# Adding x to the expert accumulators on TensorE, and a second norm that reads them tile by tile

## The chip, the cores and the metric

The kernel runs on one core of a Trainium2 chip. The metric is the time of one execution on the device in microseconds (us), lower is better. TensorE (PE) multiplies matrices into PSUM, VectorE (DVE) and ScalarE (ACT) read PSUM and SBUF, GpSimd (POOL) works on SBUF, and SyncE (SP) issues nearly all of the DMAs. Each engine runs its own program in order, and the programs meet at semaphores.

## What is computed

The input is 256 tokens of 1024 float32 values. Two layers follow one another. In each, a token mixer adds its output to x and a first norm is taken; then a mixture of 64 experts, 8 per token, and one shared expert add theirs, and a second norm is taken. The change touches the last two lines of a layer:

```python
ALPHA = (2 * DEPTH) ** 0.25
def layer_norm(x, g, b):
    mu = x.mean(-1); var = ((x - mu) ** 2).mean(-1)
    return (x - mu) * rsqrt(var + LN_EPS) * g + b
for l in range(DEPTH):                      # DEPTH = 2
    m = token_mixer(x, ...)
    x = layer_norm(ALPHA * x + m, ln1_g[l], ln1_b[l])
    f = moe_ffn(x, ...)                     # shared(x) + sum of 8 experts, each times its gate weight
    x = layer_norm(ALPHA * x + f, ln2_g[l], ln2_b[l])
```

## The kernel before

**Layout.** x_tok holds x in float32: 128 tokens on the partitions, two token tiles t, 1024 values each in natural order. For the experts a copy of x in two parts, xs_hi and xs_lo (a rounded value and the rest), is made by ACT and POOL. It isn't in natural order: value q*8+k of a token stands at place k*128+q of its tile, so that eight contiguous blocks of 128 can be loaded as the stationary operand of the gather.

**Expert stage.** Experts are taken in 16 groups of four ("quads") with 64 slots each. For a quad PE does: the gather (`gather`, L697: 32 matmuls of 256 columns from xs_lo and xs_hi by a pick matrix), the products with the first two weight matrices (`up`, L715: two calls, 64 records), the products with the third (`down_half`, L725: 32 records) for the quad before, and `add` (L749): 16 matmuls of 512 columns that scatter the results y of the quad before back to the tokens. These go into four PSUM banks that are held for the whole stage: bank 2*t + half for token tile t and left or right half of the 1024 values. The first matmuls into these banks are those of the shared expert (`shared_down`, L681), between the first quad's products and its transposes (`turn`, L735 and L740).

**Order and queues.** The order on every engine is written by hand. On PE, the first gather follows the second product of the shared expert (`shared_up(1, 1)`, L654) at once. y is written by DVE in two parts (y_hi by ACT L972, y_lo by DVE L1484). Weights arrive in four slots of 4 MB; SP issues each load after PE has signalled that the slot's last use is over (y_ps, up_done).

**End of a layer.** After the last `down_half`, PE adds y of four pieces i (X = i // 2 is the pair of experts, half = i % 2): `add(i)` for both tiles. After i = 2 the left halves are complete (added[0]), after i = 3 the right ones (added[1]). DVE then takes for each half two `x * ALPHA + bank` (L1532) and two bn_stats (L1536), then in `norm` two bn_aggr (L1171), one square root on ACT for both tiles (L1006), and for each tile two passes over 1024 values (L1176 and L1181). In the last layer SP sends each tile to the output when it is done; in the first one PE transposes each tile (`turn_x`, L519), ACT and DVE split the result into xs_hi and xs_lo (L814, L1188), and the mixer of the second layer begins (L461).

Of the kernel before, what the change touches and what calls it, by code (L numbers as in the profile page):

```python
# [23 lines left out]
R32 = mybir.dt.float32r  # L24
# [98 lines left out]
def trunk(nc, x, positions, tables, w_in, gate_b, w_branch, w_out, pool_w, pool_scale, rg_conv_w, rg_conv_b,  # L123
          rg_wa, rg_ba, rg_wx, rg_bx, rg_lambda, ln1_g, ln1_b, router_w, router_bias, exp_w1, exp_w3, exp_w2,
          sh_w1, sh_w3, sh_w2, ln2_g, ln2_b, out):
    with ExitStack() as ctx:
# [25 lines left out]
        eps = keep("eps", [2])  # L152
# [132 lines left out]
        ln, ln_sd = sig("ln", 23, 3), sig("ln_sd", 3)  # L285
        xt2_ps, xt2_dve, xt2_act, tok_hi, tok_lo = sig("xt2_ps", 4), sig("xt2_dve", 2), sig("xt2_act", 2), sig("tok_hi", 2), sig("tok_lo", 2)
        logit_ps, sig_t, biased_t, sc_tok_ps = sig("logit_ps", 1, 1), sig("sig_t", 1), sig("biased_t", 1), sig("sc_tok_ps", 1)
        route, rank_ps = sig("route", 46), sig("rank_ps", 1)
# [12 lines left out]
        added = [plain("added_left"), plain("added_right")]  # L301
# [20 lines left out]
        def _(sp):  # L322
# [17 lines left out]
            with sp.Fori(0, DEPTH) as l:  # L340
# [6 lines left out]
                sp.wait_ge(start_dve, 3)  # L347
# [103 lines left out]
            for t in range(T):  # L451
                sp.wait_ge(ln.sem, ln(DEPTH, 2 * t - 2))
                sp.dma_start(out[0, t * P:(t + 1) * P, :], x_tok[:, t]).then_inc(out_sem, 16)
# [4 lines left out]
        def _(pe):  # L458
# [71 lines left out]
            with pe.Fori(0, DEPTH) as l:  # L530
                turn_x(l, xt_ps, (-2, 0))
# [141 lines left out]
                shared_up(1, 1).then_inc(sh_ps.sem, 1)  # L673
                def shared_down():

                    pe.wait_ge(sh2_in.sem, sh2_in(l, 16))
                    pe.wait_ge(sh_h.sem, sh_h(l, 2))
                    for t in range(T):
                        for half in range(2):
                            for j in range(2):  # L680
                                nc.tensor.matmul(bank[2 * t + half][:, :], shared_h[:, j, t * P:(t + 1) * P],  # L681
                                                 shw2[:, j, half * 512:(half + 1) * 512], start=j == 0, stop=False, skip_group_check=True)
# [61 lines left out]
                def add(i):  # L744

                    X, half = i // 2, i % 2
                    for t in range(T):
# [28 lines left out]

                wait_alone(pe, tok_lo, l, 2)
                b_first = pe.snap(fours)
# [33 lines left out]
        def _(act):  # L812
# [18 lines left out]
            with act.Fori(0, DEPTH) as l:  # L831

                act.wait_ge(start_dve, 2)
# [171 lines left out]
                act.wait_ge(ln.sem, ln(l, 18))  # L1005
                nc.scalar.activation(sd[:], mv[:, :, 1], ACT.Sqrt, bias=eps[:, 0:1]).then_inc(ln_sd.sem, 1)  # L1006
# [80 lines left out]
        def _(dve):  # L1087
# [16 lines left out]
            v_.memset(eps[:, 1:2], GN_EPS).then_inc(start_dve, 1)  # L1104
            v_.memset(rows[:], 0.0).then_inc(start_dve, 1)
# [44 lines left out]
            prologue()  # L1150

# [15 lines left out]
            def norm(l):  # L1167

                wait_alone(dve, ln, l, 16)
                for t in range(T):  # L1170
                    v_.bn_aggr(mv[:, t], stats[:, t, 0:2].rearrange("p a b -> p (a b)")).then_inc(ln.sem, 1)  # L1171
                dve.wait_ge(ln_in.sem, ln_in(l, 64))
                dve.wait_ge(ln.sem, ln(l, 18))
                for t in range(T):

                    v_.scalar_tensor_tensor(x_tok[:, t], x_tok[:, t], mv[:, t, 0:1], lnp2[:, 0], ALU.subtract, ALU.mult).then_inc(ln.sem, 1)  # L1176
                    if t == 0:
                        dve.wait_ge(ln_sd.sem, ln_sd(l, 3))
                        v_.reciprocal(sd[:], sd[:]).then_inc(ln.sem, 1)
                    dve.wait_ge(ln.sem, ln(l, 20 + 2 * t))  # L1180
                    v_.scalar_tensor_tensor(x_tok[:, t], x_tok[:, t], sd[:, t:t + 1], lnp2[:, 1], ALU.mult, ALU.add).then_inc(ln.sem, 1)  # L1181
# [3 lines left out]
            with dve.Fori(0, DEPTH) as l:  # L1185
# [255 lines left out]
                for t in range(T):  # L1441
                    v_.tensor_scalar(weight[:, t], weight[:, t], den[:, t:t + 1], ROUTED_SCALE, ALU.mult, ALU.mult).then_inc(route.sem, 1)
# [25 lines left out]
                v_.tensor_tensor(shared_t, bank[2][:, :], shared_sg, ALU.mult).then_inc(sh_h.sem, 1)  # L1468
# [91 lines left out]
```

## Time and profile before

| what | us |
|---|---|
| median of 3 runs | 1509.08 (1508.49 to 1509.78) |
| the profiled execution, its own time | 1511.47 |
| its span in the trace | 1509.7 |
| PE busy | 1450.8 (96%) |
| DVE busy | 631.4 (42%) |
| ACT busy | 428.4 (28%) |
| POOL busy | 264.9 (18%) |

Times in a trace count from the start of the span. The profiled execution is 2.4 us above the median, and its own time holds 1.8 us that lie outside its span. A PE record of a matmul lasts longer than the distance to the next one, since matmuls are pipelined: what one costs is read from start to start. In the views below a row names the line, the engine and the operation, then what is written and read (for a matmul the moving operand, then the stationary one). PEld is the loading of the stationary operand, which overlaps the matmuls. A product of two float32 operands stands there as two records.

### The profile page before, as it was taken

The numbers are of one execution on the slowest core, as the hardware profiler recorded it, in microseconds if no ns is written. First come the engines' busy times: TensorE is split into PE (matmuls) and PEld (weight loads), VectorE is DVE, ScalarE is ACT, GpSimd is POOL, SyncE is SP. The second block draws the span as 40 slices with busy tenths as digits, with TensorE's granted clock in tenths as the row PEclk, the third lists the DMA queues.
The fourth block names the chain that finished last, engine by engine and source line by source line (L and its number), as shares of the span: only waits on it lengthen the run. The fifth ranks groups of instructions, "written<-read, shape, count | busy, mean of one in ns | idle before, by whom it ended". The sixth has DMA issues, their size and how long they took to land.

```text
span 1509.7 us, 22501 instructions
## 1 busy us (share of the span) xinstructions
PE 1450.8 (96%) x8538; PEld 940.8 (62%) x8538; DVE 631.4 (42%) x938; ACT 428.4 (28%) x612; POOL 264.9 (18%) x173
## 2 busy tenths in 40 slices
PE   5999999999999999999989999989999999999996
PEld 5998997554454455445479899965455445445543
DVE  5886645332223223222369775462223222322324
ACT  3465543021112112111243655521112111211211
POOL 2662442100000000000046434410000000000000
PEclk9999999999999999999989999999999999999998
DMA  7656675689999999999676567648999999999993
GB/s 243 228 170 209 217 258 223 265 353 420 420 421 421 421 421 421 421 420 419 244 229 203 179 198 240 220 195 334 399 420 419 421 421 421 421 421 420 421 419 124
DMA packets 132659, 495.93 MB, mean 329 GB/s; under 512 B 7160, under 2 KB 76136, under 8 KB 82920
## 3 DMA queue, kind: packets, MB, share of 16 engines
q1 hardware_dynamic: 131256, 494.03, 83.4%
q8 instruction: 44, 0.72, 0.2%
q0 software_dynamic: 144, 0.79, 0.1%
q10 hardware_dynamic: 1184, 0.14, 0.1%
q14 instruction: 31, 0.25, 0.1%
HBM read 493.88 MB, written 1.05 MB: 328 GB/s over the span
## 4 chain that ended last, share of the span: by engine, by line
PE 90%; DVE 5%; issue 2%; ACT 1%; DMA 0%; DVEq 0%; ACTq 0%
PE bank L715 29%; PE bank L725 15%; PE bank L697 8%; PE bank L749 8%; PE bank L461 8%; PE bank L462 8%; PE bank L463 8%; PE bank L654 1%; PE bank L681 1%; PE bank L735 1%; DVE recip_u L1273 1%; PE bank L740 1%; PE bank L648 1%; ACT whi L814 1%; DMA lam<-in_rg_lambda_dram 0%
## 5 line engine op out<-in xcount | busy, mean ns | idle before, releaser
L715 PE MATMUL bank<-weights,xg 128*64 128x512 f32 x2048 | 445.0, 592 | 0.0
L715 PEld LDWEIGHTS bank<-weights,xg 128*64 128x64 f32 x2048 | 146.9, 137 | 291.5 <-issue 291.2
L461 PE MATMUL bank<-xs_hi,wlo 128*128 128x256 f32 x768 | 220.1, 287 | 15.2 <-DVE xs_lo L1188 13.0
L318 POOL TENSOR_TENSOR wlo<-raw,whi 128x1024 fp32r<-128x1024 f32 x72 | 179.3, 2491 | 277.8 <-ACT whi L814 277.2
L725 PE MATMUL bank<-weights,m_ht 128*64 128x512 f32 x1024 | 227.2, 595 | 0.7 <-ACT m_ht L968 0.7
L462 PE MATMUL bank<-xs_lo,whi 128*128 128x256 f32 x768 | 216.2, 282 | 0.0
L463 PE MATMUL bank<-xs_hi,whi 128*128 128x256 f32 x768 | 216.1, 281 | 0.0
L814 ACT ACTIVATE whi<-raw 128x1024 fp32r<-128x1024 f32 x144 | 150.6, 1059 | 166.4 <-PE bank L463 125.9
L1080 POOL TENSOR_TENSOR pick_w<-pick,weight 128x256 f32<-128x256 f32 x64 | 37.9, 613 | 854.6 <-PE bank L740 838.0
L1489 DVE TENSOR_TENSOR m_t<-bank,m_sg 128x256 f32<-128x256 f32 x64 | 27.2, 425 | 354.3 <-ACT m_sg L964 354.3
L1484 DVE SCALAR_TENSOR_TENSOR y_lo<-bank,slot_gate,y_hi 128x512 fp32r<-128x512 f32 x128 | 96.1, 751 | 166.6 <-ACT y_hi L972 166.6
L461 PEld LDWEIGHTS bank<-xs_hi,wlo 128*128 128x128 f32 x768 | 146.1, 190 | 18.5 <-issue 13.9
L318 DVE TENSOR_TENSOR wlo<-raw,whi 128x1024 fp32r<-128x1024 f32 x72 | 114.4, 1590 | 98.1 <-ACT whi L814 97.9
L725 PEld LDWEIGHTS bank<-weights,m_ht 128*64 128x64 f32 x1024 | 71.1, 137 | 132.0 <-issue 127.5
L462 PEld LDWEIGHTS bank<-xs_lo,whi 128*128 128x128 f32 x768 | 146.0, 190 | 1.5 <-issue 1.5
L463 PEld LDWEIGHTS bank<-xs_hi,whi 128*128 128x128 f32 x768 | 145.8, 190 | 0.0
L964 ACT ACTIVATE m_sg<-bank 128x256 f32<-128x256 f32 x64 | 24.6, 385 | 405.6 <-PE bank L715 405.6
L972 ACT ACTIVATE y_hi<-bank,slot_gate 128x512 fp32r<-128x512 f32 x128 | 88.0, 687 | 144.1 <-PE bank L725 144.1
L697 PE MATMUL bank<-pick,xs_lo 128*128 128x256 f32 x512 | 126.9, 287 | 0.0
L697 PE MATMUL bank<-pick,xs_hi 128*128 128x256 f32 x512 | 123.9, 281 | 0.0
L1475 DVE COPY xg<-bank 128x512 f32<-128x512 f32 x64 | 44.3, 692 | 153.3 <-PE bank L697 153.3
L749 PE MATMUL bank<-y_lo,pick_t 128*128 128x512 f32 x256 | 103.6, 405 | 0.0
(231 smaller groups left out, 1707.5 us busy)
## 6 DMA issues: line engine op xcount, KB each, us to landing
weights<-in_exp_w_dram SPq DMA_DIRECT2D x192, 2048.0 KB, 17.8
raw<-in_w_in_dram SPq DMA_DIRECT2D x104, 512.0 KB, 4.7
raw<-in_w_branch_dram SPq DMA_DIRECT2D x24, 512.0 KB, 4.0
raw<-in_w_out_dram SPq DMA_DIRECT2D x16, 512.0 KB, 3.7
shw<-in_sh_w_dram SPq DMA_DIRECT2D x6, 1024.0 KB, 5.0
lnp<-in_ln_g_dram SPq DMA_DIRECT2D x4, 512.0 KB, 6.4
lnp<-in_ln_b_dram SPq DMA_DIRECT2D x4, 512.0 KB, 7.9
x_tok<-in_x_dram SPq DMA_DIRECT2D x2, 512.0 KB, 5.6
```

Of the source, the lines that this page charges most:

```text
L318: vec.tensor_tensor(wlo[:, s], raw[:, s], whi[:, s].bitcast(F32), ALU.subtract).then_inc(which.sem, 1)
L461: nc.tensor.matmul(o, a_lo, b_hi, start=start, stop=False, skip_group_check=True)
L462: nc.tensor.matmul(o, a_hi, b_lo, start=False, stop=False, skip_group_check=True)
L463: return nc.tensor.matmul(o, a_hi, b_hi, start=False, stop=stop, skip_group_check=True)
L697: mm = nc.tensor.matmul(o, lhs, pick[:, t].rearrange("p e c -> p (e c)"), start=t == 0 and part == 0, stop=t == 1 and part == 1)
L715: mm = nc.tensor.matmul(bank[UP_BANK[X]][64 * e:64 * e + 64, :], xg[:, k, (2 * X + e) * CAP:(2 * X + e + 1) * CAP], slots[n % SLOTS][:, :, ...
L725: mm = nc.tensor.matmul(bank[Y_BANK[i]][64 * e:64 * e + 64, :], m_ht[:, X, j, 64 * e:64 * e + 64], slots[n % SLOTS][:, X, e, j * D + half ...
L749: mm = nc.tensor.matmul(bank[2 * t + half][:, :], pick_t[:, X, t * P:(t + 1) * P], y[:, i], start=False, stop=False, skip_group_check=True)
L814: return nc.scalar.activation(o, i, ACT.Copy)
L972: nc.scalar.activation(y_hi[:, i], bank[Y_BANK[i]][:, :], ACT.Copy, scale=slot_gate[:, i // 2:i // 2 + 1]).then_inc(y_hi_done, 1)
L1475: v_.tensor_copy(xg[:, 2 * g:2 * g + 2].rearrange("p k s -> p (k s)"), bank[GATHER_BANK[g]][:, :]).then_inc(xg_dve, 1)
L1484: v_.scalar_tensor_tensor(y_lo[:, i], bank[Y_BANK[i]][:, :], slot_gate[:, i // 2:i // 2 + 1], y_hi[:, i].bitcast(F32), ALU.mult, ALU.subtr ...
```

## The change

TensorE adds x itself. `open_sums(t)` multiplies the identity (a rounded copy, ident_r, made once by DVE) with xs_lo and then xs_hi of tile t as moving operands of 512 columns, into the two banks of that tile: four matmuls for tile 0 ahead of the first gather, and four for tile 1 ahead of the shared expert's. As xs_lo and xs_hi are not in natural order, the moving operand is read in steps of 128 values (512 bytes), eight such steps and then back by one value. The sums hold x + f / ALPHA instead of ALPHA * x + f, so the gate weights and the shared expert's hidden values are scaled by 1 / ALPHA and the norm's epsilon by 1 / ALPHA². A layer norm of the one equals that of the other.

The last adds are put in another order, so that tile 0 is complete first, and the second norm (`sum_norm`) reads the banks: bn_stats from the bank, a square root per tile, and the first of the two passes per tile as two operations of 512 values from the banks. The four operations of L1532 are gone.

```diff
+                def open_sums(t):
+                    for half in range(2):
+                        for x_part in (xs_lo, xs_hi):
+                            rows_of = x_part[:].rearrange("p k s -> p (k s)")[:, t * D:(t + 1) * D].rearrange("p (k q) -> p q k", k=KD)
+                            nc.tensor.matmul(bank[2 * t + half][:, :], ident_r[:], rows_of[:, half * 64:(half + 1) * 64],
+                                             start=x_part is xs_lo, stop=False, skip_group_check=True)
                 def shared_down():
+                    pe.wait_ge(sh_h.sem, sh_h(l, 2))
+                    open_sums(1)
                     pe.wait_ge(sh2_in.sem, sh2_in(l, 16))
-                    pe.wait_ge(sh_h.sem, sh_h(l, 2))
...
+                pe.wait_ge(unit_r, 1)
                 wait_alone(pe, tok_lo, l, 2)
+                open_sums(0)
...
-                for i in range(1, 4):
-                    pe.wait_ge(y_lo_done, 16 * b_last + 13 + i)
-                    mm = add(i)
-                    if i > 1:
-                        mm.then_inc(added[i - 2], 1)
+                pe.wait_ge(y_lo_done, 16 * b_last + 14)
+                add(1)
+                pe.wait_ge(y_lo_done, 16 * b_last + 15)
+                add(2, (0,))
+                pe.wait_ge(y_lo_done, 16 * b_last + 16)
+                add(3, (0,)).then_inc(added[0], 1)
+                add(2, (1,))
+                add(3, (1,)).then_inc(added[1], 1)
...
-                act.wait_ge(ln.sem, ln(l, 18))
-                nc.scalar.activation(sd[:], mv[:, :, 1], ACT.Sqrt, bias=eps[:, 0:1]).then_inc(ln_sd.sem, 1)
+                for t in range(T):
+                    act.wait_ge(ln.sem, ln(l, (15, 18)[t]))
+                    nc.scalar.activation(sd[:, t:t + 1], mv[:, t, 1:2], ACT.Sqrt, bias=eps[:, 2:3]).then_inc(ln_sd.sem, 1)
...
             prologue()
+            v_.tensor_copy(ident_r[:], ident).then_inc(unit_r, 1)
...
+            def sum_norm(l):
+                def spread(t, first):
+                    dve.wait_ge(added[t], l + 1)
+                    for half in range(2):
+                        v_.bn_stats(stats[:, t, half], bank[2 * t + half][:, :]).then_inc(ln.sem, 1)
+                    wait_alone(dve, ln, l, first + 2)
                     v_.bn_aggr(mv[:, t], stats[:, t, 0:2].rearrange("p a b -> p (a b)")).then_inc(ln.sem, 1)
+                def scale(t, first):
+                    dve.wait_ge(ln_sd.sem, ln_sd(l, 3 + t))
+                    v_.reciprocal(sd[:, t:t + 1], sd[:, t:t + 1]).then_inc(ln.sem, 1)
+                    for half in range(2):
+                        z = slice(half * 512, (half + 1) * 512)
+                        ins = v_.scalar_tensor_tensor(x_tok[:, t, z], bank[2 * t + half][:, :], mv[:, t, 0:1], lnp2[:, 0, z], ALU.subtract, ALU.mult)
+                    ins.then_inc(ln.sem, 1)
+                    dve.wait_ge(ln.sem, ln(l, first + 2))
+                    v_.scalar_tensor_tensor(x_tok[:, t], x_tok[:, t], sd[:, t:t + 1], lnp2[:, 1], ALU.mult, ALU.add).then_inc(ln.sem, 1)
+                spread(0, 12)
+                spread(1, 15)
                 dve.wait_ge(ln_in.sem, ln_in(l, 64))
+                scale(0, 18)
+                scale(1, 21)
```

On PE, around the first gather, before (L654 is the shared expert's last product, L697 the gather):

```order
L672 MATMUL bank<-chosen,tab 128x64
L654 MATMUL bank<-xt,shw 128x256 x8
L778 ISA
L697 MATMUL bank<-pick,xs_lo 128x256
L697 MATMUL bank<-pick,xs_hi 128x256
```

and now, where `open_sums(0)` is L681 and the gather L708:

```order
L673 MATMUL bank<-chosen,tab 128x64
L655 MATMUL bank<-xt,shw 128x256 x8
L681 MATMUL bank<-xs_lo,ident_r 128x512
L681 MATMUL bank<-xs_hi,ident_r 128x512
L681 MATMUL bank<-xs_lo,ident_r 128x512
L681 MATMUL bank<-xs_hi,ident_r 128x512
L791 ISA
L708 MATMUL bank<-pick,xs_lo 128x256
```

Four matmuls have come between the two; four more of the same form stand ahead of the shared expert's `shared_down`, after the first quad's products.

On DVE, at the end of a layer, before (from the last y_lo on):

```order
L1484 SCALAR_TENSOR_TENSOR y_lo<-bank,slot_gate,y_hi 128x512
L1532 SCALAR_TENSOR_TENSOR x_tok<-x_tok,bank 128x512 x2
L1534 REGISTER_ALU
L1536 BN_STATS stats<-x_tok 128x6 x2
L1532 SCALAR_TENSOR_TENSOR x_tok<-x_tok,bank 128x512 x2
L1534 REGISTER_ALU
L1536 BN_STATS stats<-x_tok 128x6 x2
L310 REGISTER_ALU
L1171 BN_AGGR mv<-stats 128x2 x2
```

and now, down to the end of the second tile:

```order
L1191 BN_STATS stats<-bank 128x6 x2
L1193 BN_AGGR mv<-stats 128x2
L1191 BN_STATS stats<-bank 128x6 x2
L311 REGISTER_ALU
L1193 BN_AGGR mv<-stats 128x2
L1207 REGISTER_ALU
L1197 RECIPROCAL sd<-sd 128x1
L1200 SCALAR_TENSOR_TENSOR x_tok<-bank,mv,lnp_85 128x512 x2
L1203 SCALAR_TENSOR_TENSOR x_tok<-x_tok,sd,lnp_85 128x1024
L1197 RECIPROCAL sd<-sd 128x1
L1200 SCALAR_TENSOR_TENSOR x_tok<-bank,mv,lnp_85 128x512 x2
L1202 REGISTER_ALU
```

The statistics of tile 0 now start the series, and the four sums with x_tok have left it.

## Rows read from the trace of the kernel before

**Rows 1.** The page: busy time and share; PE's clock and DMA in 40 slices.

```profile
PE 1450.8 (96%) x8538; PEld 940.8 (62%) x8538; DVE 631.4 (42%) x938; ACT 428.4 (28%) x612; POOL 264.9 (18%) x173
...
PEclk9999999999999999999989999999999999999998
DMA  7656675689999999999676567648999999999993
```

**Rows 2.** Timeline of PE, the same point of two quads: start, length, engine, line.

```profile
358.69 0.60 PE L735 MATMUL bank<-tab,m_h 128*128 128x128 f32 x4
...
388.00 0.60 PE L735 MATMUL bank<-tab,m_h 128*128 128x128 f32 x4
```

**Rows 3.** Waits of SP's queue, 290 to 752 us: in total, times, longest.

```profile
SPq L367 <- PE bank L725: 205.2, 14, 16.8
```

**Rows 4.** The weight load issued near 701 us: issue, time to landing, its use.

```profile
699.88 0.89 SPq L367 DMA_DIRECT2D weights<-in_exp_w_dram  x2
```

**Rows 5.** DMA issues from 700.5 to 701.2 us: KB, median us to landing.

```profile
weights<-in_exp_w_dram SPq DMA_DIRECT2D x1, 2048.0 KB, 25.3
```

**Rows 6.** Timeline of PE, the last quad's L715 of the first layer.

```profile
721.96 13.90 PE L715 MATMUL bank<-weights,xg 128*64 128x512 f32 x64
```

**Rows 7.** Chain of waits, 255 to 330 us: start, length, what.

```profile
271.95 3.51 PE bank L654 x16
275.46 3.83 PE bank L697 x32
...
293.17 7.07 PE bank L681 x16
```

**Rows 8.** Timeline, 260 to 275 us: POOL's split of x, DVE's first pick.

```profile
260.82 5.68 POOL L1067 TENSOR_TENSOR xs_lo<-x_tok,xs_hi 128x1024 fp32r<-128x1024 f32 x2 [24.56 <-ACT xs_hi L814]
...
273.38 0.75 DVE L1461 TENSOR_TENSOR pick<-tab,rank 128x256 fp32r<-128x256 f32 x2
```

**Rows 9.** Chain of waits near 1480 us: the 16 matmuls of one quad's adds.

```profile
1480.32 3.86 PE bank L749 x16
```

**Rows 10.** PE's weight loads at full clock, 245 to 248 us: durations min/median/max.

```profile
L519 PEld LDWEIGHTS bank<-tab,x_tok x8: 188/193/196, 245.9 to 246.8; 128*128 128x128 f32 x8
```

**Rows 11.** The same for L735, 329 to 330 us.

```profile
L735 PEld LDWEIGHTS bank<-tab,m_h x4: 138/140/142, 329.2 to 329.6; 128*128 128x128 f32 x4
```

**Rows 12.** The copies of L814 on ACT, all of the run: durations min/median/max.

```profile
L814 ACT ACTIVATE whi<-raw x144: 1040/1062/1080, 10.5 to 980.3; 128x1024 fp32r<-128x1024 f32 x144
...
L814 ACT ACTIVATE xs_hi<-x_tok x4: 2042/2063/2088, 258.7 to 1005.1; 128x1024 fp32r<-128x1024 f32 x4
```

**Rows 13.** Timeline of DVE at the end of the second layer.

```profile
1494.53 0.75 DVE L1484 SCALAR_TENSOR_TENSOR y_lo<-bank,slot_gate,y_hi 128x512 fp32r<-128x512 f32 x1 [2.25 <-ACT y_hi L972]
...
1495.83 1.28 DVE L1532 SCALAR_TENSOR_TENSOR x_tok<-x_tok,bank 128x512 f32<-128x512 f32 x2 [0.55 <-PE bank L749]
...
1497.15 1.29 DVE L1536 BATCH_NORM_STATS2 stats<-x_tok 128x6 f32<-128x512 f32 x2
1498.36 1.26 DVE L1532 SCALAR_TENSOR_TENSOR x_tok<-x_tok,bank 128x512 f32<-128x512 f32 x2
...
1501.08 0.28 DVE L1171 BATCH_NORM_AGGREGATE mv<-stats 128x2 f32<-128x12 f32 x2
...
1502.79 1.28 DVE L1181 SCALAR_TENSOR_TENSOR x_tok<-x_tok,sd,lnp 128x1024 f32<-128x1024 f32 x1
...
1505.31 1.28 DVE L1181 SCALAR_TENSOR_TENSOR x_tok<-x_tok,sd,lnp 128x1024 f32<-128x1024 f32 x1
```

**Rows 14.** DVE groups from 1440 us on: busy, mean ns of one.

```profile
L1536 DVE BATCH_NORM_STATS2 stats<-x_tok 128x6 f32<-128x512 f32 x4 | 2.6, 686 | 0.1
...
L1508 DVE TENSOR_REDUCE slot_gate<-bank 128x2 f32<-128x512 f32 x2 | 1.4, 682 | 0.0
```

**Rows 15.** Timeline between the layers: PE's transposes of tile 1, its first product.

```profile
762.20 1.97 PE L519 MATMUL bank<-tab,x_tok 128*128 128x128 f32 x8 [0.55 <-DVE x_tok L1181]
...
765.42 0.57 PE L461 MATMUL bank<-xs_hi,wlo 128*128 128x256 f32 x1 [1.25 <-DVE xs_lo L1188]
```

**Rows 16.** Windows there: PE, PEld, DVE, ACT, POOL busy, granted clock, DMA.

```profile
755.00:765.00 10.00, 3.94 (x16) 3.14 (x16) 7.95 (x12) 4.80 (x9) 2.36 (x1) 0.50 0.29 96
765.00:769.00 4.00, 3.58 (x17) 3.58 (x18) 3.67 (x5) 2.83 (x3) 2.04 (x1) 0.53 0.48 126
```

**Rows 17.** Timeline of DVE, the start of the kernel.

```profile
19.87 0.17 DVE L1148 SCALAR_TENSOR_TENSOR lam_t<-lam_t 128x8 f32<-128x8 f32 x1
20.16 2.48 DVE L1188 TENSOR_TENSOR xs_lo<-bank,xs_hi 128x512 fp32r<-128x512 f32 x4
```

More of the change, by code:

```diff
@@ L151, in trunk @@
         sd = keep("sd", [T])
-        eps = keep("eps", [2])
+        eps = keep("eps", [3])
+        ident_r = keep("ident_r", [P], R32)
         scratch = keep("scratch", [1])
@@ L300, in trunk @@
         y_ps, y_hi_done, y_lo_done = plain("y_ps"), plain("y_hi_done"), plain("y_lo_done")
-        added = [plain("added_left"), plain("added_right")]
+        added, unit_r = [plain("added_first"), plain("added_second")], plain("unit_r")
         table_loaded = sig("table_loaded", 1, 1)
@@ L681, in shared_down @@
                                 nc.tensor.matmul(bank[2 * t + half][:, :], shared_h[:, j, t * P:(t + 1) * P],
[L682 removed]
+                                                 shw2[:, j, half * 512:(half + 1) * 512], start=False, stop=False, skip_group_check=True)
                 def gather(q, first=False):
@@ L742, in turn, with add @@
                     mm.then_inc(pick_t_ps, 1)
-                def add(i):
+                def add(i, tiles=range(T)):
                     X, half = i // 2, i % 2
-                    for t in range(T):
+                    for t in tiles:
                         for y in (y_lo, y_hi):
@@ L1104, in _ @@
             v_.memset(eps[:, 1:2], GN_EPS).then_inc(start_dve, 1)
+            v_.memset(eps[:, 2:3], LN_EPS / ALPHA ** 2).then_inc(start_dve, 1)
             v_.memset(rows[:], 0.0).then_inc(start_dve, 1)
@@ L1467, in _ @@
                 dve.wait_ge(sh_sg.sem, sh_sg(l, 1))
-                v_.tensor_tensor(shared_t, bank[2][:, :], shared_sg, ALU.mult).then_inc(sh_h.sem, 1)
+                v_.scalar_tensor_tensor(shared_t, bank[2][:, :], 1.0 / ALPHA, shared_sg, ALU.mult, ALU.mult).then_inc(sh_h.sem, 1)
                 dve.wait_ge(sh_ps.sem, sh_ps(l, 2))
@@ L1526, in _ @@
                     y_rest(4 * b_last + 3, i)
-                for half in range(2):
-                    dve.wait_ge(added[half], l + 1)
-                    for t in range(T):
-                        z = x_tok[:, t, half * 512:(half + 1) * 512]
-                        ins = v_.scalar_tensor_tensor(z, z, ALPHA, bank[2 * t + half][:, :], ALU.mult, ALU.add)
-                    ins.then_inc(route.sem, 1)
-                    dve.wait_ge(route.sem, route(l, 45 + half))
-                    for t in range(T):
-                        v_.bn_stats(stats[:, t, half], x_tok[:, t, half * 512:(half + 1) * 512]).then_inc(ln.sem, 1)
-                norm(l)
+                sum_norm(l)
 def kernel(**inputs):
```

25 lines of the change are left out of this document (7 added, 18 removed).

## The prediction, made before the changed kernel was run

> **What bounds the kernel now.** I read the page first, then the expert stage, since it holds most of the time, and last the two stretches that the change touches. PE is busy for 96% of the span; DVE, at 42%, only matters where PE waits for it [rows 1]. In the expert stage both PE and the DMA engines look full [rows 1], so the question is which of them sets the pace. One quad takes 29.3 us from transpose to transpose on PE, as much from each quad to the next, without a gap [rows 2]. SP in turn waits for PE before it can load a slot: 205 us in 14 waits [rows 3]. So PE sets the pace. The DMA is close behind: the load of 2 MB that is issued second in the pair at 699.88 us, so about 700.8, takes 25.3 us and lands at 726.1 [rows 4, 5], and PE uses it in the second half of the 13.9 us that begin at 721.96, at 728.9 [rows 6]. That leaves 2.8 us at the end of the stage. What a matmul costs there is therefore paid in full, and what delays PE by a few us at the start of the stage delays the loads behind it as well, since they wait for PE. The margin stays as it is, and every such us goes into the end.
>
> At the end of a layer it is the other way round: PE has nothing to do until DVE has finished the norm. The series on DVE from 1495.83 to 1506.59 us is one chain without idle time, 10.8 us [rows 13]. In the first layer the same chain ends in PE's transposes at 762.20 and, through the split of x, in the first product of the next mixer at 765.42 [rows 15]. So the change takes work from a stretch where DVE sets the end and adds work to one where PE does, in each layer.
>
> **Part 1, the matmuls that bring x in.** There are 8 per layer, 16 in all, of 512 columns each, fp32r against a 128x128 stationary operand, the form of the adds of L749. Is there cover for them? POOL has finished xs_lo at 266.5, and DVE the first pick at 274.13 [rows 8], but the chain has PE on L654 from 271.95 to 275.46 and on the gather right after it, and on L681 from 293.17 [rows 7]. Both places lie in an unbroken row of PE work, so nothing hides them. A place in a gap of PE would have done so, but it isn't where they are put.
>
> The price with a contiguous moving operand is known: 3.86 us for 16 adds, 0.24 each, of which the steady distance is about 0.23 [rows 9]. Here the operand is read in steps of 512 bytes, and no matmul of this kernel reads its moving operand with a step. The nearest rows are the stationary operands and ACT. The transposes of x_tok load 128 values in steps of 32 bytes and take 193 ns for it at the full clock; the same load from contiguous m_h takes 140 [rows 10, 11]. That is 53 ns more for 128 values, 0.41 ns each, and 128 columns at 2.4 GHz are 53 ns: such a read goes at half the rate. ACT reads 1024 values of x_tok in steps of 32 bytes in 2.06 us, of contiguous raw in 1.06 [rows 12], which is again about half the rate.
>
> The Trainium skill speaks against this change here: "Advanced Engine Details and Errata", section "SBUF Cachelines", says that SBUF is laid out in lines of 16 bytes, and that an access which moves to another line each time pays a penalty. By that rule the matmuls cost more than the adds; without it, they cost the same. The rows on the stationary operand and on ACT agree with it, and no row here shows it for a moving operand.
>
> I take the rate of the stationary load, since it is the same engine: 0.23 + 512 x 0.41 ns = 0.44 us, and 0.43 if the fixed part of a matmul hides some of it. Bounds: 0.23 (no penalty), and ACT's whole time per value, 2.0 ns x 512 = 1.03 us. With 0.43, the 16 cost 6.9 us; the bounds are 3.7 and 16.5.
>
> **Part 2, the end of a layer.** Removed: four L1532 of 0.68 us, which start 0.61 to 0.64 apart, so about 2.5 us of DVE. The rest is new arithmetic in the same series. PE's last adds have the same count in another order. Tile 0 needs y_lo of the fourth piece, which ends at 1495.28 [rows 13]; after it PE does two matmuls, so DVE starts at about 1496.1 instead of 1495.83, 0.3 later. From there, with the distances of the rows before [rows 13]: two bn_stats 1.29, the wait and bn_aggr 0.24, two bn_stats 1.29, wait, bn_aggr and reciprocal 0.44, then for each tile 1.28 + 0.03 + 1.28, and 0.1 for the second reciprocal: 8.5 us, so the end is at 1504.6 instead of 1506.6. The square roots of ACT lie beside tile 1's statistics. For operations that now read a bank instead of SBUF I take the same price: a reduction of 512 values from a bank takes 0.682 us, bn_stats of 512 from SBUF 0.686 [rows 14].
>
> A page says otherwise. The Trainium skill, "VectorE: DVE Perf Modes", section "The TRN2 errata — SBUF-src ops pay a fixed extra latency per instruction", gives 120 cycles fixed for a PSUM source against 58 for SBUF; by its figures I estimate 65 ns for each of 8 operations, 0.5 us a layer, and a time 1 us above mine. The trace doesn't agree, with 682 ns against 686.
>
> The saving is 2.0 us in each layer. In the second the last output transfer moves with it. In the first, PE's transposes of tile 0 are done even earlier, tile 1 follows 2.0 us earlier, and SP's queue, whose small loads wait for the end of the norm, and its weight pieces behind them move by as much. ACT must be ready: its square root ends about 2 us earlier too, so its table load and first copy move with it. PE runs there at the lower clock level: 0.50 granted from 755 to 765 us and 0.53 to 769, so most of the first 3.3 us of products from 765.42 on run at 1.2 GHz [rows 15, 16]. Where the clock comes back in the new kernel I can't tell; half of 3.3 us bounds it, 1.6 us either way. Together: -4.0 us, bounds -2.4 to -5.6.
>
> **Part 3, small.** One memset and the copy of the identity on DVE at the start. L1188 begins the split of x right behind the prologue, with no idle time [rows 17], so the copy of 128 columns is paid: 0.2 us, bounds 0 and 0.3. The scale factors sit in operations that were there. Each of two added waits on PE (unit_r, and sh_h that now comes ahead) is for work long done. Tile by tile, ACT has one more square root, beside DVE's work.
>
> **Sum.** 6.9 - 4.0 + 0.2 = +3.1 us on the profiled execution, 1511.47, gives 1514.6. That execution was 2.4 us above the median, so on the median of 1509.08 it gives 1512.2. A measurement of this kernel can tell about 0.2%, 3.0 us, from no change. My forecast lies on that line: a loss so small that it may well not show.
>
> **Rivals.** *A moving operand with steps costs nothing extra*: PE might fetch it far enough ahead. Against it stand the stationary loads and ACT; for it, that eight transposes with such loads follow one another as fast as contiguous ones, starts 0.11 us apart [rows 10, 11], so that path has some slack. Then 3.7 - 4.0 + 0.2 = -0.1, 1509.0: no change. The two parts cancel.
>
> *The steps cost much more*, the rival that is clearly slower: the walk by 512 bytes may hit the same part of the memory each time, where the steps of 32 bytes of the known rows don't. The place is the same 16 matmuls, and it decides from 0.43 us each upward: every 0.1 us more is 1.6 us. At 0.73, halfway between my price and the bound, 11.7 - 3.8 = +7.9, 1517.0; at 1.03, +12.7, 1521.8.
>
> *The gap between the layers gives back more*: PE idles 2 us less between the layers and the clock doesn't fall or returns before the mixer starts. With the cheap matmuls that is -0.1 - 1.6, 1507.4, still within 0.2%; only with a shorter norm than I count is it faster by more than 3 us.
>
> **Chances.** The forecast (a price between 0.35 and 0.5) 0.46, halved by the line of 0.2%: 0.23 the same, 0.23 slower. No extra cost 0.33: 0.31 the same, 0.02 faster. Much more 0.16, slower. The gap 0.05: 0.03 faster, 0.02 the same. Sums: faster 0.05, the same 0.56, slower 0.39. The range has to take in the first two and the lower half of the third: from 1507.4 to 1517.0. Outside remain the upper half of the third, 0.08, and the tails.
>
> **What would show it.** The distance from start to start of the eight matmuls on ident_r in each layer: 0.23, 0.43 or more. The gather's start moves by four of them, the first transposes of the experts by eight, and every later quad by the same, with 29.3 us from quad to quad. DVE's series at the end: 8.5 us from its first bn_stats, 0.68 us for each read of a bank, and no idle time. The first product of the second mixer: 2.0 us closer to the last add. The forecast is wrong if the quads' distance changes, if a PE wait for weights appears late in the stage, if bn_stats from a bank takes longer, or if the clock row between the layers differs.

## The result, and the profile after

The changed kernel has a median of 1516.69 us (1514.32 to 1517.0, 6 runs), the kernel before, run beside it, 1509.47 (1508.49 to 1513.14, 6 runs). The ratio is 1.0037, interval 1.0027 to 1.0048: slower by 5.6 us by the ratio (the two medians lie 7.2 apart). The forecast was 1512.2, a loss of 3.1. The time lies within the range, but near its upper end. The profiled execution of after took 1516.78 us, its span is 1514.9, where before had 1511.47 and 1509.7. So the two traces differ by 5.2 us of span, about what the ratio gives, and can be laid side by side.

A line of the page of after, which answers to [rows 1]:

```profile
PE 1458.9 (96%) x8554; PEld 945.6 (62%) x8554; DVE 625.1 (41%) x938; ACT 428.4 (28%) x614; POOL 263.9 (17%) x173
```

There are 16 more matmuls, and PE is busy for 8.1 us longer. DVE is busy for 6.3 us less. The page can't say more, since it doesn't tell which of these microseconds lay on the path.

The chain of waits of after, 255 to 330 us, from the last DVE operation of the routing on (start, length, what). It answers to [rows 7]:

```profile
270.58 0.30 DVE chosen L1461
...
272.25 3.51 PE bank L655 x16
275.76 1.96 PE bank L681 x4
277.72 3.83 PE bank L708 x32
281.54 13.88 PE bank L726 x64
295.43 2.20 PE bank L681 x4
297.62 6.87 PE bank L692 x16
```

Both groups of four (L681) stand in the chain with nothing beside them: 1.96 and 2.20 us. The shared expert's matmuls behind the second group take 6.87 instead of 7.07, so that group really costs 2.0. The timeline of PE at the first group (start, length, engine, line, shapes):

```profile
275.41 0.83 PE L681 MATMUL bank<-xs_lo,ident_r 128*128 128x512 f32 x1
276.04 0.70 PE L681 MATMUL bank<-xs_hi,ident_r 128*128 128x512 f32 x1
276.54 0.69 PE L681 MATMUL bank<-xs_lo,ident_r 128*128 128x512 f32 x1
277.03 0.69 PE L681 MATMUL bank<-xs_hi,ident_r 128*128 128x512 f32 x1
277.51 0.32 PE L708 MATMUL bank<-pick,xs_lo 128*128 128x256 f32 x1
```

From start to start it is 0.63, 0.50, 0.49 and 0.48 us. The steady price is 0.49, where I had put 0.43 and an add with a contiguous operand takes 0.23 [rows 9].

DVE at the end of the second layer, after, which answers to [rows 13]. The bracket at the end of a row is the idle time before it and who ended it:

```profile
1503.21 1.30 DVE L1191 BATCH_NORM_STATS2 stats<-bank 128x6 f32<-128x512 f32 x2 [0.82 <-PE bank L760]
...
1504.78 1.24 DVE L1191 BATCH_NORM_STATS2 stats<-bank 128x6 f32<-128x512 f32 x2
1506.18 0.21 DVE L1193 BATCH_NORM_AGGREGATE mv<-stats 128x2 f32<-128x12 f32 x1 [0.15 <-DVE stats L1191]
...
1506.43 1.39 DVE L1200 SCALAR_TENSOR_TENSOR x_tok<-bank,mv,lnp 128x512 f32<-128x512 f32 x2
1507.86 1.28 DVE L1203 SCALAR_TENSOR_TENSOR x_tok<-x_tok,sd,lnp 128x1024 f32<-128x1024 f32 x1
...
1509.13 1.39 DVE L1200 SCALAR_TENSOR_TENSOR x_tok<-bank,mv,lnp 128x512 f32<-128x512 f32 x2
1510.56 1.28 DVE L1203 SCALAR_TENSOR_TENSOR x_tok<-x_tok,sd,lnp 128x1024 f32<-128x1024 f32 x1
```

The series runs from 1503.21 to 1511.84: 8.6 us instead of 10.8. The half that was meant to gain does gain.

Points of the two traces laid side by side give the whole balance. "`chosen`" is the start of PE's first matmul on the tile `chosen`, and "first down" is the first product with the third weight matrix, where the shared expert's part is over:

| stretch | before, us | after, us | difference |
|---|---|---|---|
| start of the span to `chosen`, layer 1 | 270.62 | 270.92 | +0.30 |
| `chosen` to first down, layer 1 | 34.25 | 38.21 | +3.96 |
| first down to last down | 443.83 | 443.82 | 0 |
| last down to the end of the norm | 13.45 | 11.57 | -1.88 |
| end of the norm to the first product of layer 2 | 3.27 | 3.58 | +0.31 |
| that product to `chosen`, layer 2 | 249.66 | 250.13 | +0.47 |
| `chosen` to first down, layer 2 | 34.25 | 38.22 | +3.97 |
| first down to last down | 443.83 | 443.82 | 0 |
| last down to the end of the norm | 13.44 | 11.58 | -1.86 |

Together +5.3, which is the difference of the spans (5.2). The long stretch of the quads hasn't changed at all; no wait for weights has come. Differences of 1 us or so in the mixers mean little, since single executions of before alone lie up to 6 us apart (1508.28 to 1514.61 in 35 runs). Much of that scatter goes with the granted clock: of the 64 executions of before that were run beside the experiments, the 15 with a mean granted clock of 0.982 or less have spans of 1508.6 to 1512.6 us, the 15 with 0.989 or more 1506.5 to 1508.0.

### The profile page after: what moved, and what is told of

It is laid out like the page before. It is cut to its first block, busy times and chain, and to the rows that moved or that the text cites. A ratio compares the mean times of both kernels' runs of the same rounds, so it can differ in the third digit from the quotient of the medians.

```text
span 1514.9 us, 22523 instructions
## 1 busy us (share of the span) xinstructions
PE 1458.9 (96%) x8554; PEld 945.6 (62%) x8554; DVE 625.1 (41%) x938; ACT 428.4 (28%) x614; POOL 263.9 (17%) x173
## 4 chain that ended last, share of the span: by engine, by line
PE 87%; issue 6%; DVE 5%; ACT 1%; DMA 0%; POOL 0%; DVEq 0%; ACTq 0%; POOLq 0%
PE bank L726 28%; PE bank L736 14%; PE bank L708 8%; PE bank L462 8%; PE bank L760 8%; PE bank L464 8%; PE bank L463 8%; PE bank L655 1%; PE bank L692 1%; PE bank L746 1%; PE bank L751 1%; DVE recip_u L1301 1%; PE bank L649 1%; ACT whi L830 1%; PE bank L681 1%
## 5 line engine op out<-in xcount | busy, mean ns | idle before, releaser
L319 DVE TENSOR_TENSOR wlo<-raw,whi 128x1024 fp32r<-128x1024 f32 x72 | 110.0, 1529 | 94.8 <-ACT whi L830 94.6
L708 PE MATMUL bank<-pick,xs_lo 128*128 128x256 f32 x512 | 126.6, 286 | 0.0
L708 PE MATMUL bank<-pick,xs_hi 128*128 128x256 f32 x512 | 123.9, 282 | 0.0
```

What stands on the lines that cost most here:

```text
L319: vec.tensor_tensor(wlo[:, s], raw[:, s], whi[:, s].bitcast(F32), ALU.subtract).then_inc(which.sem, 1)
L708: mm = nc.tensor.matmul(o, lhs, pick[:, t].rearrange("p e c -> p (e c)"), start=t == 0 and part == 0, stop=t == 1 and part == 1)
```

## The experiments

All ratios are to the kernel before, run beside them on the same chip.

| kernel | where x is added | ratio | interval |
|---|---|---|---|
| e0_after_again | the changed kernel, again | 1.0029 | 1.0016 to 1.0041 |
| e1_contiguous | as changed, operand read without steps | 1.0002 | 0.9991 to 1.0013 |
| e2_no_x | nowhere | 0.9971 | 0.9960 to 0.9982 |
| e3_in_gap | tile 0's four in PE's wait for `chosen` | 1.0004 | 0.9992 to 1.0015 |
| e5_whole_early | float32 x_tok; tile 0's in the wait in the first norm | 0.9988 | 0.9979 to 0.9998 |
| e8_order_alone | by DVE, tile by tile | 1.0002 | 0.9990 to 1.0014 |
| e6_hybrid | tile 0's as in e5, tile 1's by DVE | 0.9980 | 0.9971 to 0.9989 |
| e7_all_in_gaps | both tiles' in waits of PE | 0.9956 | 0.9940 to 0.9972 |

**The changed kernel again** (no edit). It gives the scatter of the main result.

> The changed kernel itself once more, beside the kernel before and the variants, since single executions of one kernel lie up to 6 us apart. From the first comparison: ratio 1.0037. By the terms that the traces show (16 matmuls at 0.49 us, so 7.9 us; two tails at -1.9 us; 0.3 to 1 us between the layers and at the start) it should be +4.5 to +5 us, 1.0031. The rest of the first comparison, up to 7 us between the medians, is scatter by my theory; the rival is a further cost in the mixers, where the profiled execution lost 2 us more: then the ratio stays above 1.004.

Measured: 1515.45 us against 1510.85, +4.4 by the ratio. The first comparison said +5.6. The intervals overlap; the true loss is about 5.

**Are the steps the price?** e1 has the same 16 matmuls and reads 512 neighbouring values (so x goes to the wrong columns of the sum; only the time is of use):

```diff
-                            rows_of = x_part[:].rearrange("p k s -> p (k s)")[:, t * D:(t + 1) * D].rearrange("p (k q) -> p q k", k=KD)
-                            nc.tensor.matmul(bank[2 * t + half][:, :], ident_r[:], rows_of[:, half * 64:(half + 1) * 64],
+                            rows_of = x_part[:].rearrange("p k s -> p (k s)")[:, t * D + half * 512:t * D + (half + 1) * 512]
+                            nc.tensor.matmul(bank[2 * t + half][:, :], ident_r[:], rows_of,
```

> The sixteen matmuls of open_sums read the same number of values in the order in which they lie, without the steps of 512 bytes (so x is added in a wrong order of its values). My theory: each of these matmuls costs 0.23 us from start to start instead of the 0.49 us that the changed kernel shows, so the run is 16 x 0.26 = 4.2 us below the changed kernel, about 1.4 us above the kernel before (ratio about 1.001). Rival: the 0.49 us is the price of a first use of bank or operand, not of the steps; then nothing changes and the ratio stays at 1.0037.

Measured: 1511.08 against 1510.95, ratio 1.0002. The chain of waits of e1 there:

```profile
271.56 3.51 PE bank L655 x16
275.07 0.92 PE bank L681 x4
275.99 3.84 PE bank L708 x32
279.84 13.88 PE bank L726 x64
293.72 1.13 PE bank L681 x4
294.85 6.87 PE bank L692 x16
```

The groups of four cost 0.92 and 1.13 instead of 1.96 and 2.20, and the stretch from `chosen` to first down grows by 1.88 us instead of 3.96: 0.235 each. So the steps cost 2.08 a layer, 4.2 in all, and with them gone the change would be no change, as the first rival had it.

**The two halves apart.** e2 leaves the matmuls out (and so x out of the second sum) and keeps the rest:

```diff
-                    open_sums(1)
...
-                                                 shw2[:, j, half * 512:(half + 1) * 512], start=False, stop=False, skip_group_check=True)
+                                                 shw2[:, j, half * 512:(half + 1) * 512], start=j == 0, stop=False, skip_group_check=True)
...
-                open_sums(0)
```

> open_sums is left out, so x isn't added at all before the second norm; all else is the changed kernel. My theory: the first gather and the shared expert's last product move up by 2.0 us each per layer, 7.9 us in all below the changed kernel, and the tail of each layer keeps its saving of 1.9 us. Against the kernel before: -3.8 us from the two tails, +1 to +1.6 us from the start and the stretch between the layers, so about 2.5 us faster (ratio 0.9983). Rival: the tails save nothing that lasts, since the mixer of the second layer waits for something else; then the run is within 1 us of the kernel before.

Measured: 1506.32 against 1510.95, 0.9971, -4.4 us (-2.7 to -6.0 by the interval), where I had expected -2.5. From last down to the end of the norm it shows -1.87 in both layers, and 0 from `chosen` to first down; 0.7 us are lost between the layers. These parts give -3.0. The mixer of the second layer is 2.5 us shorter in this one execution (247.18 against 249.66), in a stretch that the change doesn't touch. The halves add up: +7.9 (3.96 + 3.97) by the trace, and -3.75 (1.88 + 1.87), is +4.2, before the 0.3 between the layers and the copy at the start.

**Tile by tile, without the matmuls.** e8 keeps the new order of the last adds and of the norm, but DVE adds x, and the first of the two passes is one of 1024 values from x_tok again:

```diff
...
-                        v_.bn_stats(stats[:, t, half], bank[2 * t + half][:, :]).then_inc(ln.sem, 1)
+                        z = x_tok[:, t, half * 512:(half + 1) * 512]
+                        ins = v_.tensor_tensor(z, z, bank[2 * t + half][:, :], ALU.add)
+                    ins.then_inc(route.sem, 1)
+                    dve.wait_ge(route.sem, route(l, 45 + t))
+                    for half in range(2):
+                        v_.bn_stats(stats[:, t, half], x_tok[:, t, half * 512:(half + 1) * 512]).then_inc(ln.sem, 1)
...
```

> One part alone: the last adds and the norm go tile by tile, but DVE still adds x to each bank (four operations of 512 values per layer) and PE does not. My theory: the saving of a tail is the four operations taken from DVE, not the order; with them back, each tail is 0.3 to 0.6 us longer than in the kernel before, so +1 to +2 us against before (1.001). Rival: the order tile by tile is what saves, since tile 0's part runs beside PE's last adds; then this kernel is 2 to 4 us faster than before.

Measured: 1511.09 against 1510.85, 1.0002. Its DVE at the end of the second layer:

```profile
1497.16 1.28 DVE L1190 TENSOR_TENSOR x_tok<-x_tok,bank 128x512 f32<-128x512 f32 x2 [0.83 <-PE bank L759]
1498.48 1.29 DVE L1194 BATCH_NORM_STATS2 stats<-x_tok 128x6 f32<-128x512 f32 x2
...
1500.04 1.23 DVE L1190 TENSOR_TENSOR x_tok<-x_tok,bank 128x512 f32<-128x512 f32 x2
...
1506.89 1.28 DVE L1204 SCALAR_TENSOR_TENSOR x_tok<-x_tok,sd,lnp 128x1024 f32<-128x1024 f32 x1
```

The series takes 11.0 us, and from last down to the end of the norm it is 0.5 longer than before. So the order alone loses 0.5 a layer by the trace (1.0 in all, within the interval of the ratio), and the whole gain comes from the four sums that DVE no longer does.

**Other places for the matmuls.** In e3 tile 0's four stand ahead of PE's wait for `chosen`, the steps stay:

```diff
+                pe.wait_ge(unit_r, 1)
+                wait_alone(pe, tok_lo, l, 2)
+                open_sums(0)
                 pe.wait_ge(route.sem, route(l, 32))
...
-                pe.wait_ge(unit_r, 1)
-                wait_alone(pe, tok_lo, l, 2)
-                open_sums(0)
```

> open_sums(0) stands before the wait for the chosen experts, where PE idles for 1.44 us, instead of before the gather. My theory: of its 2.0 us 1.4 us are hidden per layer, 2.9 us in all, so 2.9 us below the changed kernel (ratio to before about 1.0018). Rival: the gap is used up by something else that moves there (the products of shared_up behind it are late), and less than 1 us is won.

Measured: 1511.9 against 1510.95, 1.0004. The timeline of PE in e3:

```profile
268.52 0.83 PE L673 MATMUL bank<-xs_lo,ident_r 128*128 128x512 f32 x1
...
270.14 0.69 PE L673 MATMUL bank<-xs_hi,ident_r 128*128 128x512 f32 x1
270.65 0.35 PE L680 MATMUL bank<-chosen,tab 128*128 128x64 f32 x2
...
275.05 0.47 PE L711 MATMUL bank<-pick,xs_lo 128*128 128x256 f32 x1
```

The four take 2.1 us from the first start to the first matmul on `chosen`, and the gather comes 4.40 us after that one (before 4.49). From `chosen` to first down it is 36.26 us, 1.95 less than in after. I had expected 1.4 us a layer to be hidden, by the idle time that the trace gives ahead of `chosen`; all of the group is. That idle time is counted from the end of a record, and a record lasts longer than the distance to the next matmul, so the place holds more than the row says. The same instructions at the same rate cost 2.0 us a layer at one place and nothing at the other.

e5 takes x in float32 from x_tok, where it is in natural order: tile 0's matmuls between PE's transposes of the two tiles after the first norm, tile 1's ahead of `shared_down`. A float32 matmul is two records of 0.43 us, so tile 1's two matmuls put 1.73 us on the path, in place of 1.98, and tile 0's nothing:

```diff
-                        for x_part in (xs_lo, xs_hi):
...
+                        nc.tensor.matmul(bank[2 * t + half][:, :], ident, x_tok[:, t, half * 512:(half + 1) * 512],
+                                         start=True, stop=False, skip_group_check=True)
...
-                turn_x(l, xt2_ps, (7, 12))
+                turn_x(l, xt2_ps, (7, 12), between=lambda: open_sums(0))
```

> x is added in float32 from x_tok, whose 512 values lie together: one matmul of two records (0.86 us) per half instead of two of 0.49 us. Tile 0 is added between the transposes of the two tiles after the first norm, where PE idles for 4 us, tile 1 ahead of the shared expert's product as in the changed kernel. No rounded identity is made. My theory: tile 0 costs nothing, tile 1 costs 1.7 us, so per layer 2.3 us below the changed kernel, 4.5 us in all, plus 0.3 us at the start: ratio to before about 1.0005. If the clock does not fall in the gap, because PE has less idle time there, up to 1.5 us per layer more is won. Rival: the transposes of tile 1 wait behind the two matmuls and the clock falls as before; then 3 us below the changed kernel at most.

Measured: 1509.52 against 1510.95, 0.9988 (-1.8 us), where I had expected 1.0005. The parts that I can name give -0.3; the rest is taken up under e7.

e6 is e5 with tile 1's x added by DVE as in e8. Its diff against e5:

```diff
-                    open_sums(1)
...
+                    if t == 1:
+                        for half in range(2):
+                            z = x_tok[:, t, half * 512:(half + 1) * 512]
+                            ins = v_.tensor_tensor(z, z, bank[2 * t + half][:, :], ALU.add)
...
```

> Tile 0's x is added by PE in float32 in the 4 us gap after the first norm (as in e5_whole_early), tile 1's x by DVE at the end of the layer. My theory: against e5_whole_early PE is relieved of 1.7 us per layer, DVE's series grows by two operations, 1.25 us; so 0.9 us in all below e5_whole_early, ratio to before about 0.998. Rival: the reads of x_tok and the added wait cost more than the 1.7 us, and it is no faster than e5_whole_early.

Measured: 1507.63 against 1510.85, 0.998. Last down to the end of the norm is 0.7 us shorter than before in each layer, and the path of PE is untouched.

**A version that beats both.** Tile 1's matmuls can't stand ahead of `chosen` in e5, since banks 2 and 3 hold the shared expert's first products then. e7 moves those to banks 6 and 5 (ACT and DVE read them there, and the first gather and the first products wait until they have):

```diff
-                        mm = nc.tensor.matmul(bank[2 + m][:, j * S:(j + 1) * S], shw[:, m, k, j * P:(j + 1) * P], xt[:, k],
+                        mm = nc.tensor.matmul(bank[6 - m][:, j * S:(j + 1) * S], shw[:, m, k, j * P:(j + 1) * P], xt[:, k],
...
+                pe.wait_ge(route.sem, route(l, 1))
                 shared_up(1, 0)
+                open_sums(1)
                 pe.wait_ge(route.sem, route(l, 32))
```

> e5_whole_early, with tile 1's x in the gap before the chosen experts too: the shared expert's first two products go to banks 6 and 5, so that tile 1's banks 2 and 3 are free there. All of x is then added where PE idles. My theory: PE's path pays nothing for x, 1.7 us per layer less than e5_whole_early, and the two tails keep their 1.9 us: 5 to 6 us below the kernel before, ratio 0.9965. Rival: the matmuls do not fit into the 1.4 us of idle time, or the waits for banks 6 and 5 hold the first gather back; then it gains less than 1 us on e5_whole_early.

Measured: 1504.12 us (1502.78 to 1506.55) against 1510.85, 0.9956: 6.6 us faster than before. The timeline of PE in e7, with the transposes (L519) on both sides of tile 0's matmuls:

```profile
244.41 1.05 PE L519 MATMUL bank<-tab,x_tok 128*128 128x128 f32 x8
245.29 1.88 PE L646 MATMUL bank<-x_tok,tab 128*128 128x512 f32 x4
249.15 1.16 PE L519 MATMUL bank<-tab,x_tok 128*128 128x128 f32 x8 [1.97 <-DVE x_tok L1183]
...
266.36 1.88 PE L646 MATMUL bank<-x_tok,tab 128*128 128x512 f32 x4
268.07 0.34 PE L678 MATMUL bank<-chosen,tab 128*128 128x64 f32 x2
```

Even with the four in it, the first gap leaves 1.97 us idle. From `chosen` to first down e7 needs 34.16 us, 0.09 less than before, and the norm is 1.88 shorter as in after; 0.2 us are lost between the layers. That accounts for 3.8 us. The other 2.8 (0.4 to 5.3 by the interval) are not shown by any run: e5 and e6, which share tile 0's place, are also faster than their parts, by 1.5 and 1.6 us (their parts: e5 3.46 - 3.75, e6 twice -0.7).

The traces say where the time is: e7 reaches `chosen` of the first layer at 268.07 us instead of 270.62, and its second mixer takes 247.49 instead of 249.66. They also say what differs there, the granted clock: 1.00 from 110 to 125 us and 0.89 from 245 to 260 in e7, against 0.89 and 0.77 before. But e8, whose mixers are those of after, has 1.00 and 0.89 too and reaches `chosen` at 268.92, so one execution proves nothing about the new place. Over the runs, e7 had a mean granted clock of 0.987 to 0.990. The 11 of the 29 executions of before beside it with 0.987 or more have a median span of 1507.6 us (all 29: 1509.0), e7 has 1502.1. Against those the difference is 5.5 us, and 1.7 are left above the parts. So the rest goes in part with the clock; whether matmuls in these gaps raise it or the six runs of e7 were lucky stays open.

**What a step costs.** e4, of which one execution was taken and its trace read, adds 28 matmuls a layer in `shared_down` ahead of `open_sums(1)`: six forms in fp32r and two in float32, all of 512 values, with steps of 1, 2, 4, 8, 32 and 128 values (four each), then float32 with 1 and 128 (two each).

```diff
+                    flat = xs_hi[:].rearrange("p k s -> p (k s)")[:, 0:1024]
+                    for step in (1, 2, 4, 8, 32, 128):
+                        by = flat.rearrange("p (n s) -> p s n", s=step)
+                        moving = flat[:, 0:512] if step == 1 else by[:, 0:step // 2]
+                        for n in range(4):
+                            nc.tensor.matmul(bank[2 + n % 2][:, :], ident_r[:], moving, start=True, stop=False, skip_group_check=True)
```

> A measurement of the disputed price. Ahead of the second group of open_sums stand 28 matmuls more per layer into the same two banks, which the real ones overwrite: identity against 512 values of xs_hi, four each with steps of 1, 2, 4, 8, 32 and 128 values (4 to 512 bytes), and in float32 two with step 1 and two with step 128. Read is the distance from start to start. My theory, that a read which goes to another 16 bytes each time runs at half the rate: 0.23 us at steps of 1 and 2 values, 0.49 us from a step of 4 values on, the same at 8, 32 and 128. Rival, that the long walk by 512 bytes is the trouble: 0.23 us up to a step of 8 or 32 values and 0.49 us only at 128. The float32 matmuls cost 0.86 us at step 1; at step 128 0.86 too if their four passes leave the read enough time, or about 1.9 us if each pass is slowed as in fp32r.

The windows of e4, one from the first start of each form to the first of the next (window, its length in us, PE busy, PEld busy, granted clock, DMA). The first window holds about 0.3 us for the first matmul and 0.23 for each of the three behind it; the others are divided by four:

```profile
294.60:295.62 1.02, 1.01 (x4) 0.86 (x5) 1.00 1.00 418
295.62:297.43 1.81, 1.81 (x5) 0.81 (x4) 1.00 1.02 430
297.43:299.27 1.84, 1.84 (x5) 0.83 (x4) 1.00 1.01 427
299.27:301.00 1.73, 1.73 (x5) 0.82 (x4) 1.00 1.00 417
301.00:302.73 1.73, 1.73 (x5) 0.82 (x4) 1.00 1.01 421
302.73:304.74 2.01, 2.01 (x5) 0.63 (x3) 1.00 1.02 420
```

And its two float32 forms, two matmuls of two records each:

```profile
304.74:306.48 1.74, 1.73 (x4) 0.77 (x4) 1.00 1.00 410
306.48:309.90 3.42, 3.42 (x5) 0.60 (x3) 1.00 0.93 388
```

From start to start one matmul takes 0.233 us without a step, 0.453 with steps of 2 values, 0.46 with 4, 0.43 with 8 and 32, and 0.50 with 128, the walk of the change (0.49 there). In float32 a record goes from 0.43 to 0.86. I had expected 0.23 for a step of 2, where each 16 bytes still give two values, and that fell: each of the five steps tried about halves the rate, and its length hardly matters. Only the walk over 512 bytes that turns back after eight costs 0.06 more, at one length only, so whether the distance or the turning back does it is open.

## Why the prediction was right and where it missed

**What bounds the kernel: right.** First down to last down is 443.83 and 443.82 us: each quad keeps its 29.3, no wait for weights comes, and what PE is given ahead of it moves the end by as much.

**Part 1, no cover: right.** Both groups of four stand in the chain, and e3 shows the other side: at a place in a gap of PE four of them cost nothing.

**Part 1, the price: the mechanism right, the term too small.** The estimate took the rate of the stationary load, half of full, and gave 0.43 us. Half is what e4 measures at steps of 8 and 32 values (32 and 128 bytes), 0.432, and the stationary load whose rate I took has just such a step of 32 bytes [rows 10]. The walk of this change takes 0.49. Sixteen times 0.06 is 1.0 us of the miss: 7.9 instead of 6.9. That is the idea of the second rival, that the walk of 512 bytes is dearer than other steps, at a fifth of the 0.3 us that I gave it; why it is dearer no run shows. The first rival, steps at no cost, is refuted: e1 against after is 4.2 us by the stretches from `chosen` to first down (4.1 by the ratios of e1 and e0).

Its sentence from the Trainium skill, "Advanced Engine Details and Errata", section "SBUF Cachelines", pointed the right way, that such matmuls cost more than the adds. The same section wants at least two hits on a line of 16 bytes to absorb the access latency, which would have let a step of two float32 values go at full rate; e4 measures 0.453 against 0.233 us there, so the measurement decides against that part.

**Part 2, the series on DVE: right to 0.13 us a layer.** It takes 8.6 us where 8.5 was forecast, it starts 0.27 after where before's did (0.3 forecast, counted from last down), and the gain is 1.88 and 1.86 instead of 2.0. bn_stats costs the same from a bank as from SBUF. A group of after for it (durations min/median/max, first and last start):

```profile
L1191 DVE BATCH_NORM_STATS2 stats<-bank x8: 646/680/701, 755.9 to 1505.3; 128x6 f32<-128x512 f32 x8
```

That is 680 ns against 686 [rows 14]. What I had left out is that one pass of 1024 values (1.28) is now two of 512, which take 1.39 together: 0.11 more per tile, 0.22 in the series; shorter waits for ACT and in the aggregation gave half of it back. Two tails: 0.26 us of the miss.

The rule I weighed there, of the Trainium skill, "VectorE: DVE Perf Modes", section "The TRN2 errata — SBUF-src ops pay a fixed extra latency per instruction", would have added 65 ns to each of 8 operations, an estimate of 0.5 us a layer. The trace doesn't agree for bn_stats, at 680 ns against 686, and the whole series is only 0.1 us above my sum.

**Part 2, "ACT must be ready: ... its table load and first copy move with it": failed.** They move less: counted from last down, the last square root ends 2.1 us earlier than before, and the table load starts only 1.2 earlier. The timeline between the layers, before, ACT's idle time ahead of its table load in the bracket:

```profile
760.09 1.28 ACT L835 ACT_TABLE_LOAD   x1 [2.84 <-issue]
...
761.49 1.04 ACT L814 ACTIVATE whi<-raw 128x1024 fp32r<-128x1024 f32 x1
...
762.61 2.36 POOL L318 TENSOR_TENSOR wlo<-raw,whi 128x1024 fp32r<-128x1024 f32 x1 [49.86 <-ACT whi L814]
```

And after:

```profile
763.11 1.28 ACT L851 ACT_TABLE_LOAD   x1 [3.73 <-issue]
...
764.52 1.04 ACT L830 ACTIVATE whi<-raw 128x1024 fp32r<-128x1024 f32 x1
...
765.64 2.36 POOL L319 TENSOR_TENSOR wlo<-raw,whi 128x1024 fp32r<-128x1024 f32 x1 [48.64 <-ACT whi L830]
...
768.10 0.57 PE L462 MATMUL bank<-xs_hi,wlo 128*128 128x256 f32 x1 [1.55 <-POOL wlo L319]
```

ACT sits idle for 3.73 us after its last square root instead of 2.84, and no engine stands there as releaser ("issue"). Its copy whi comes right behind the table load, POOL's wlo behind that, and PE's first product now waits for wlo, where before it waited for DVE's xs_lo [rows 15]. PE gets 0.31 us less of the gain, and from 0 (e6) to 0.8 us (e3) less in the other kernels: in e2 the gap of ACT is 4.20 us, and the first product comes 4.00 after the norm instead of 3.27. So a second chain, of which I had said that it moves along, is the next limit there.

What ACT does in that gap is to go back to the top of its loop over the layers, and there the DMA rows have a likely cause. The queues in the gap (packets, MB, share of the 16 engines), 757.1 to 759.9 us before and 759.3 to 762.9 after; before:

```profile
q1 hardware_dynamic: 172, 0.16, 17.3%
...
q14 instruction: 1, 0.01, 1.3%
```

and after:

```profile
q1 hardware_dynamic: 860, 0.85, 71.1%
...
q14 instruction: 1, 0.01, 0.6%
```

In each of the eleven traces one transfer of instructions (8 KB, q14) starts in this gap, and ACT's next instruction comes 1.2 to 1.5 us after that transfer has landed. Before, it starts 0.9 us after ACT's branch; after, 2.0; in e2 2.4, in e3 2.6, in e6 1.0, in e8 0.9. q1 carries the weights of the next mixer. They have all landed 9.6 to 10.0 us behind last down in every trace. ACT branches 8.4 us behind it before and 6.3 after, since the norm is shorter. So ACT now asks for its next instructions while those loads still fill the DMA engines, and gets them later. That the q14 transfer is the one ACT waits for is read from this order of times alone; no run moved the loads to try it, and the share of DMA doesn't tell how long the delay is (e2 waits longer than after, at a lower share of 62%).

**Part 2, the clock between the layers.** I had bounded it by 1.6 us either way. After has 0.50 granted from 765 to 772 us and the mixer behind it is 0.5 us slower, within the scatter. The third rival, that this gap gives back more, didn't happen: it gave back less.

**Part 3: too small to tell.** `chosen` of the first layer comes 0.30 us later in after (0.2 forecast), but 0.3 to 0.4 earlier than before in e0, e1 and e2, which have the same copy.

**Sum.** +5.3 in the traces instead of +3.1: 1.0 from the price of a step, 0.26 from the tails, 0.3 from ACT, 0.1 from the start, and 0.5 from the second mixer, which is scatter. With the second comparison, +4.4, the price alone would be most of the miss. I gave 0.56 to no measurable difference because my forecast lay on the line of 3.0 us; a step's true price puts it past.

## What to carry to other kernels

A moving operand of TensorE cost about twice the time with each of the five steps tried here (2 to 128 values of 4 bytes), so an order of storage that suits one use (the gather's stationary operand) has to be paid for at the next: read the copy in natural order, even in float32, where one matmul is two records of 0.43 us against two fp32r matmuls of 0.49. Work moved from one engine's tail to another costs what its place makes it cost: the same four matmuls were 2.0 us ahead of the gather and nothing in the wait for `chosen`, so look for a wait of that engine first, and free the banks it needs. When a wait shrinks, list every chain that ends at the same instruction, with its own slack; here the second one took 0.3 us of the gain. The way back to the top of a loop is such a chain: look at what the DMA queues carry at that moment.

## What the runs showed that I had not expected

- A step of 2 values (8 bytes) is as dear as one of 32 (128 bytes): 0.453 and 0.432 us against 0.233 for 512 columns at the full clock, and 0.49 to 0.50 for the walk of 512 bytes.
- ACT's idle time between its last square root of a layer and its first table load of the next isn't fixed: 2.84 us before, 3.73 after, 4.20 in e2, 2.78 in e6, 2.49 in e8. It is long where ACT branches back while the next weights are still being loaded, and a transfer of instructions lands shortly before each restart.
- Two passes of 512 values that read a bank take 0.738 us each in their records but 1.39 together, one of 1024 from SBUF 1.28.
